# Normalization in two halves on VectorE, and the shared expert moved around the router, in a two-layer hybrid decoder step

**Trace summary.** How to read it: one execution, slowest core, us unless ns; L and a number is a source line. 1 busy time by engine, 2 the same in 40 slices (tenths; PEclk the granted TensorE clock), 3 DMA queues, 4 the chain that set the end, 5 groups by cost and what they waited for, 6 DMA issues and landing times.

```text
span 1933.9 us, 28161 instructions
## 1 busy us (share of the span) xinstructions
PE 1753.5 (91%) x11215; PEld 1002.9 (52%) x11215; DVE 662.0 (34%) x1664; ACT 354.6 (18%) x797; POOL 692.9 (36%) x754
## 2 busy tenths in 40 slices
PE   6897889899999999999679789898999999999974
PEld 3772467455555555555367336654555555555533
DVE  3873335322112312222479622631221122122216
ACT  3231322111113111111031221311111111111101
POOL 1214103345445454544112140143444545445420
PEclk9997699899999999999879788898999999999996
DMA  9447655998999999999934675589999999999943
GB/s 305 137 164 239 212 196 213 416 373 293 403 400 386 360 379 373 367 376 348 345 128 134 213 249 198 217 359 412 358 382 365 367 351 373 373 357 374 367 167 150
DMA packets 216639, 588.89 MB, mean 305 GB/s; under 512 B 67705, under 2 KB 147277, under 8 KB 162622
## 3 DMA queue, kind: packets, MB, share of 16 engines
q1 hardware_dynamic: 146224, 506.99, 68.8%
q0 software_dynamic: 67232, 79.73, 12.1%
q10 hardware_dynamic: 3054, 0.38, 0.2%
HBM read 775.22 MB, written 56.95 MB: 430 GB/s over the span
## 4 chain that ended last, share of the span: by engine, by line
PE 76%; DVE 7%; DMA 7%; issue 5%; SPq 2%; ACT 1%; another core or an unknown queue 1%; POOL 1%; POOLq 0%; DVEq 0%; ACTq 0%
PE ps L1335 35%; PE ps L1348 16%; PE ps L900 8%; PE ps L1055 4%; DMA xg<-hrows,idx_x 3%; PE ps L1235 3%; PE ps L943 2%; DMA ypart<-yrows_k 2%; PE ps L1288 1%; SPq L618 1%; PE ps L929 1%; PE ps L1318 1%; DMA vbuf<-in_cache_v 1%; DMA raw<-in_w_ada 1%
## 5 line engine op out<-in xcount | busy, mean ns | idle before, releaser
L1335 PE MATMUL ps<-raw,xTs 128*64 128x256 f32 x6144 | 745.8, 394 | 1.7 <-ACT xTs L1600 1.4
L1335 PEld LDWEIGHTS ps<-raw,xTs 128*64 128x64 f32 x6144 | 419.5, 136 | 268.8 <-issue 37.8
L849 POOL DMA_INDIRECT yrows_k<-ytok,idx_y x192 | 195.8, 1020 | 522.0 <-DVE ytok L2019 478.0
L1348 PE MATMUL ps<-dn,scratch 128*64 128x512 f32 x1536 | 361.9, 592 | 3.3 <-issue 1.8
L2013 DVE TENSOR_TENSOR scratch<-scratch,ps 128x128 f32<-128x128 f32 x192 | 55.1, 287 | 764.4 <-ACT scratch L1622 658.6
L842 POOL DMA_INDIRECT xg<-hrows,idx_x x192 | 198.1, 1032 | 113.9 <-issue 57.7
L2019 DVE COPY ytok<-ps 128x512 f32<-128x512 f32 x192 | 132.7, 691 | 163.7 <-PE ps L1348 116.2
L1348 PEld LDWEIGHTS ps<-dn,scratch 128*64 128x64 f32 x1536 | 108.3, 135 | 147.2 <-issue 112.7
L1622 ACT ACTIVATE scratch<-ps 128x128 f32<-128x128 f32 x192 | 53.2, 277 | 688.5 <-PE ps L1335 634.0
L1600 ACT ACTIVATE xTs<-ps 128x512 f32<-128x512 f32 x192 | 114.4, 597 | 350.5 <-PE ps L900 318.6
L900 PEld LDWEIGHTS ps<-cst,xg 128*128 128x128 f32 x768 | 81.8, 142 | 171.2 <-issue 146.1
(11 more groups left out here) (372 smaller groups left out, 1462.4 us busy)
## 6 DMA issues: line engine op xcount, KB each, us to landing
raw<-in_exp_w_gate SPq DMA_DIRECT2D x128, 1024.0 KB
raw<-in_exp_w_up SPq DMA_DIRECT2D x128, 1024.0 KB
dn<-in_exp_w_down SPq DMA_DIRECT2D x128, 1024.0 KB
wide<-in_w_ada SPq DMA_DIRECT2D x32, 1024.0 KB, 7.7
wide<-in_w_in SPq DMA_DIRECT2D x16, 1024.0 KB, 8.5
ypart<-yrows_k SPq DMA_DIRECT2D x16, 1024.0 KB, 11.8
raw<-in_w_ada SPq DMA_DIRECT2D x14, 1024.0 KB
kbuf<-in_cache_k POOLq DMA_DIRECT2D x32, 256.0 KB, 3.3
```

The costliest lines, as they stand in the source:

```text
L849: pool.indirect_dma_start(yrows_k.rearrange("t (h d) -> (t h) d", h=2), bass.IndirectOffsetOnAxis(ap=idx_y[:, b:b + 1], axis=0), ytok[n % ...
L1335: ins = mm(ps[64 * h:64 * h + 64, 2 + n % 2, 0:256], xTs[n % 2][:, k % 4, 64 * (k // 4):64 * (k // 4) + 64], w[:, k, h], start=k == 0, sto ...
L1348: ins = mm(ps[64 * h:64 * h + 64, 5 + n % 2, :], actT[:, n % 2, 64 * j:64 * j + 64], dn[n % NDOWN][:, j, 512 * h:512 * h + 512], start=j = ...
```

**Timings so far.**

| | us |
|---|---|
| the profiled execution's own time | 1935.61 |
| its span in the trace | 1933.9 |
| TensorE matmuls busy | 1753.5 (91%) |
| VectorE busy | 662.0 (34%) |
| ScalarE busy | 354.6 (18%) |
| GpSimd busy | 692.9 (36%) |
| chain that ended last: TensorE's share | 76% |
| chain that ended last: VectorE's share | 7% |
| shared down-projection, layer 0 (L1318, 318.11 to 327.18) | 9.07 |
| final norm's scaling on VectorE (L1682, 8 operations) | 3.32 |
| one expert step, from one gate_up to the next | 6.19 |

**Computes.**

```python
def rmsnorm(x, g):
    y = x * lax.rsqrt(jnp.mean(x * x, axis=-1, keepdims=True) + EPS)
    return y * g

for l in range(DEPTH):                                   # DEPTH = 2
    h = rmsnorm(x, norm1_g[l]) * (1.0 + sc1) + sh1
    proj = h @ w_in[l]
    ...                                                  # pooling, attention, state space
    x = x + g1 * (mix @ w_out[l])
    h2 = rmsnorm(x, norm2_g[l]) * (1.0 + sc2) + sh2
    # moe_ffn(h2): 64 experts, 8 chosen per token by sigmoid scores within 4 of 8 groups
    routed = sum_over_chosen_experts(gate * (silu(h2 @ wg[e]) * (h2 @ wu[e])) @ wd[e])
    shared = (silu(h2 @ sg) * (h2 @ su)) @ sd
    x = x + g2 * (routed + shared)
y = rmsnorm(x, final_g)
```

**Modification.** In the norm, ScalarE's shift is gone. VectorE multiplies `xT` by the reciprocal root for all tokens in two wide operations, one for each half of the chunks; then, half by half, it scales and shifts the prompt's columns with one operation a chunk, and the samples' columns with one multiplication and one addition a half. TensorE is released once a half, not once a chunk. In layer 0 the first norm's wide operations run before the modulation is ready. In the MoE part TensorE does all four shared chunks before the counting of places, and the shared down-projection before the table; VectorE multiplies the shared activations before it waits for the places. Two small operations that make the gather and scatter indices change order.

```diff
-            for k in range(KD):
-                W(h_ready, KD + 1 + k)
+                if k % (KD // 2) == 0:
+                    W(h_ready, 3 + k // (KD // 2))
                 ins = mm(ps[0:NE, 5, 0:T], rw[:, k, :], hT[:, k, :], start=k == 0, stop=k == KD - 1)
...
-                if f in (1, 3):
+                if f == 1:
                     ins.then_inc(sh_made.sem, 1)
-                if f == 0:
-                    W(chosen_ready)
-                    ...
-                    ins.then_inc(places_made.sem, 1)
-
-            for t in range(3):
-                n = P if t < 2 else NS
-                W(picks_ready, t + 1)
-                ...
-                ins.then_inc(table_made.sem, 1)
+            ins.then_inc(sh_made.sem, 1)
+
+            W(chosen_ready)
+            ...
+            ins.then_inc(places_made.sem, 1)
 
             W(sh_act)
             ...
                 ins.then_inc(sh_down.sem, 1)
+
+            for t in range(3):
+                n = P if t < 2 else NS
+                W(picks_ready, t + 1)
+                ...
+                ins.then_inc(table_made.sem, 1)
...
-        def shift(layer, first, c0):
-            for k in range(KD):
-                se.wait_ge(h_scaled.sem, h_scaled.by(layer, first + k + 1))
-                act_(hT[:, k, 0:NP_], hT[:, k, 0:NP_], ACT.Identity, bias=modT[:, c0 + k, 0:1]).then_inc(h_ready.sem, 1)
...
+        halves = [slice(0, KD // 2), slice(KD // 2, KD)]
         def norm_root(wait_sum, bank, var_done, wait_sd):
             ...
             chain(v.reciprocal(rstd[:, :], rstd[:, :]))
-        def norm_scale(A, B, done):
-            if B is None:
-                for k in range(KD):
-                    stt(hT[:, k, :], xT[:, k, :], A[:, k:k + 1], rstd[:, :], ALU.mult, ALU.mult).then_inc(done, 1)
-                return
-            hs_ = hT[:, :, NP_:T]
-            chain(tt(hs_, xT[:, :, NP_:T], rstd[:, NP_:T].unsqueeze(1).to_broadcast([P, KD, NS]), ALU.mult))
-            chain(tt(hs_, hs_, A[:, :, 1:NC], ALU.mult))
-            tt(hs_, hs_, B[:, :, 1:NC], ALU.add)
-            for k in range(KD):
-                stt(hT[:, k, 0:NP_], xT[:, k, 0:NP_], A[:, k, 0:1], rstd[:, 0:NP_], ALU.mult, ALU.mult).then_inc(done, 1)
+            return [chain.mark(tt(hT[:, ks, :], xT[:, ks, :], rstd[:, :].unsqueeze(1).to_broadcast([P, KD // 2, T]), ALU.mult))
+                    for ks in halves]
+        def norm_scale(scaled, A, B, done):
+            for ks, link in zip(halves, scaled):
+                chain.wait(link)
+                if B is None:
+                    for k in range(ks.start, ks.stop):
+                        ins = ts(hT[:, k, :], hT[:, k, :], A[:, k:k + 1], None, ALU.mult)
+                else:
+                    decode = chain.mark(tt(hT[:, ks, NP_:T], hT[:, ks, NP_:T], A[:, ks, 1:NC], ALU.mult))
+                    for k in range(ks.start, ks.stop):
+                        ts(hT[:, k, 0:NP_], hT[:, k, 0:NP_], A[:, k, 0:1], B[:, k, 0:1], ALU.mult, ALU.add)
+                    chain.wait(decode)
+                    ins = tt(hT[:, ks, NP_:T], hT[:, ks, NP_:T], B[:, ks, 1:NC], ALU.add)
+                ins.then_inc(done, 1)
...
             v.memset(masked[:, :, :], 0.0)
             dve.sem_inc(params_free, 1)
+            W(sh_silu)
+            W(sh_made, 2)
+            tt(act_sh[:, :, :], act_sh[:, :, :], ps[:, 2:4, 0:T], ALU.mult).then_inc(sh_act.sem, 1)
             W(places_made)
...
-            W(sh_silu)
-            W(sh_made, 2)
-            tt(act_sh[:, :, :], act_sh[:, :, :], ps[:, 2:4, 0:T], ALU.mult).then_inc(sh_act.sem, 1)
             W(table_made, 3)
             chain(ts(idx_f, table, 1.0 / TOPK, PAD / TOPK - 0.4375, ALU.mult, ALU.add))
+            ts(idx_y[:, :], table, 2.0, cst[:, K_Y:K_Y + 1], ALU.mult, ALU.add)
             chain(ts(idx_f, idx_f, ROUND, ROUND, ALU.add, ALU.subtract))
             ts(idx_x[:, :], idx_f, 2.0, half[:, 1:2], ALU.mult, ALU.add).then_inc(rows_ready.sem, 1)
-            ts(idx_y[:, :], table, 2.0, cst[:, K_Y:K_Y + 1], ALU.mult, ALU.add)
```

More of the change, by code:

```diff
@@ L409, in program @@
     sd_ready = sig("sd_ready", 2)
-    h_scaled, h_ready = sig("h_scaled", 2 * KD), sig("h_ready", 2 * KD)
+    h_ready = sig("h_ready", 4)
     proj_made = sig("proj_made", PROJ)
@@ L1052, in _ @@
                 for k in range(KD):
-                    if i == 0:
-                        W(h_ready, 1 + k)
+                    if i == 0 and k % (KD // 2) == 0:
+                        W(h_ready, 1 + k // (KD // 2))
                     ins = mm(ps[:, i % 2, 0:T], w[:, k, P * (i % 2):P * (i % 2) + P], hT[:, k, :],
@@ L1288, in _ @@
                     ins = mm(ps[:, f, 0:T], w[:, k, P * (f % 2):P * (f % 2) + P], hT[:, k, :], start=k == 0, stop=k == KD - 1)
-                if f in (1, 3):
+                if f == 1:
                     ins.then_inc(sh_made.sem, 1)
-                if f == 0:
-                    W(chosen_ready)
[L1293 to L1299, removed]
-                    ins.then_inc(places_made.sem, 1)
-            for t in range(3):
-                n = P if t < 2 else NS
-                W(picks_ready, t + 1)
-                for k in range(TOPK):
-                    ins = mm(ps[:, 6, 256:256 + BLOCKS], pick_a[t % 2][0:n, k, :], pick_b[0:n, t, k, :],
-                             start=t + k == 0, stop=(t, k) == (2, TOPK - 1), skip_group_check=True)
-                ins.then_inc(table_made.sem, 1)
+            ins.then_inc(sh_made.sem, 1)
+            W(chosen_ready)
+            before = cst[:, K_BEFORE:K_BEFORE + P]
+            for t in range(4):
+                dst = ps[:, 6, NE * t:NE * t + NE]
+                for u in range(min(t, 2) + 1):
+                    ins = mm(dst, before if u == t else ones, chosen[:, u, :], start=u == 0, stop=u == t, skip_group_check=True)
+                if t == 3:
+                    ins = mm(dst, ones[0:NS, :], chosen[0:NS, 2, :], start=False, stop=True, skip_group_check=True)
+            ins.then_inc(places_made.sem, 1)
             W(sh_act)
@@ L1319, in _ @@
                 ins.then_inc(sh_down.sem, 1)
+            for t in range(3):
+                n = P if t < 2 else NS
+                W(picks_ready, t + 1)
+                for k in range(TOPK):
+                    ins = mm(ps[:, 6, 256:256 + BLOCKS], pick_a[t % 2][0:n, k, :], pick_b[0:n, t, k, :],
+                             start=t + k == 0, stop=(t, k) == (2, TOPK - 1), skip_group_check=True)
+                ins.then_inc(table_made.sem, 1)
             def turn_x(n):
@@ L1390, in _ @@
         sum_squares(0, squares_1, DEPTH, sumsq.sem)
-        pe.wait_ge(h_ready.sem, h_ready.by(DEPTH, KD))
+        pe.wait_ge(h_ready.sem, h_ready.by(DEPTH, 2))
         for t in range(3):
@@ L1488, in _ @@
                 root()
-            shift(layer, 0, 0)
             rows_to = [(rowsP[:, 0, :], ps[:, 7, :]), (rowsP[:, 1, :], ps[:, 7, :]), (rowsS[:, 0:512], ps[0:NS, 0, :]),
@@ L1590, in _ @@
             W(var_ready, 2)
-            root()
-            shift(layer, KD, 24)
+            act_(rstd[:, :], rstd[:, :], ACT.Sqrt).then_inc(sd_ready.sem, 1)
             def copy_x(n):
@@ L1809, in _ @@
         prepare_angle(0)
-        norm_root(lambda: dve.wait_ge(sumsq.sem, sumsq.by(0, 1)), 3, var_ready.sem,
+        scaled = norm_root(lambda: dve.wait_ge(sumsq.sem, sumsq.by(0, 1)), 3, var_ready.sem,
                            lambda: dve.wait_ge(sd_ready.sem, sd_ready.by(0, 1)))
@@ L1821, in _ @@
             if layer > 0:
-                norm_root(lambda: W(sumsq, 1), 0, var_ready.sem, lambda: W(sd_ready, 1))
-            norm_scale(scA[:, 0], modT[:, 0:8, :], h_scaled.sem)
+                scaled = norm_root(lambda: W(sumsq, 1), 0, var_ready.sem, lambda: W(sd_ready, 1))
+            norm_scale(scaled, scA[:, 0], modT[:, 0:8, :], h_ready.sem)
             if layer == 0:
@@ L2007, in _ @@
             W(out_added, KD)
-            norm_root(lambda: W(sumsq, 2), 4, var_ready.sem, lambda: W(sd_ready, 2))
-            norm_scale(scA[:, 1], modT[:, 24:32, :], h_scaled.sem)
+            norm_scale(norm_root(lambda: W(sumsq, 2), 4, var_ready.sem, lambda: W(sd_ready, 2)), scA[:, 1], modT[:, 24:32, :], h_ready.sem)
             def activate(n):
@@ L2185, in _ @@
             dve.sem_inc(x_ready.sem, 1)
-        norm_root(lambda: dve.wait_ge(sumsq.sem, sumsq.by(DEPTH, 1)), 0, var_ready.sem,
+        scaled = norm_root(lambda: dve.wait_ge(sumsq.sem, sumsq.by(DEPTH, 1)), 0, var_ready.sem,
                            lambda: dve.wait_ge(sd_ready.sem, sd_ready.by(DEPTH, 1)))
-        norm_scale(finalg, None, h_ready.sem)
+        norm_scale(scaled, finalg, None, h_ready.sem)
     for cm in reversed(ctx_list):
```

**Predicted.** The prediction took TensorE to bound the kernel, the chain of waits being 76% its own. Its terms summed as 2 x (4.9 + 1.5) + 6 + 1.2 - 0.2 = 19.8 us, so 1955 us, range 1946 to 1962.

**Effect.** New time over old: 1.0107, so slower.

The kernel after takes 1956.29 us, the median of 4 runs (1954.2 to 1957.7), beside 1935.55 us before in the same comparison. The ratio is 1.0107, with a 95% interval of 1.0092 to 1.0124: slower by 20.7 us (17.8 to 24.0). The profiled execution's span went from 1933.9 to 1955.4 us.

A forecast was written before the change was run, and what follows sets the result against it.

The forecast's parts named there:

- The norms: Both second norms and layer 1's first: TensorE starts 2.0 us later, 6 us in all; final norm plus 1.2 us.
- The later first turn: Routing in each layer: places come later, the gather stands in the open, first turn 4.9 us later besides the norm.
- The gather's start to the first turn: After the routing: the gather's start and landing, some 4.5 us, stand in the open, from near 327.4 to near 331.9.
- the clock's 1.5 us per layer: At the wait for the first gather: TensorE's idle time costs clock, an estimated 1.5 us a layer.
- the 0.2 us forecast as a gain in layer 0's first norm: Layer 0's first norm gains about 0.2 us, its wide part being done early.
- The other side: Expert steps: weight transfers pace them, giving the later start back; gather within 2 us; near 1932 us; chance of faster 0.04.

**Why the sum was right and one step of it wrong.**

**The main cause.** TensorE works in program order, and the change took its shared-expert work from where it covered the latency of others, and delayed its release after the norms. It idled 5.91 us for the first gather of rows in layer 0 and 6.04 us in layer 1, where it had idled none; and behind three norms its first matmul came 2.2 to 2.6 us later. The kernel became 20.7 us slower, ratio 1.0107 (1.0092 to 1.0124). With the new norm alone it was 9.3 us slower (5.6 to 13.2), with the new order alone 9.5 (6.0 to 13.0); the two add up to 18.8 of the 20.7.

**The norms: the size held.** The forecast was 2.0 us later at three norms and 1.2 at the final one. From the sum of squares to the logits the traces show 2.25 and 2.24 us more, and 2.55 us at layer 1's first norm; at the final one the time from the start of VectorE's scaling to the first transpose grew from 3.38 to 4.63 us, so by 1.25. The reason was the one given, two wide multiplications and four scalings ahead of the release. With each half's multiplication moved directly ahead of its own scaling the logits came 1.2 us later instead of 2.25, and the kernel was only 2.5 us slower (0 to 5.2). The wide operation was priced from 2.28 us for 2048 columns; the two took 2.43 us. The Trainium skill, "VectorE: DVE Perf Modes", in "The TRN2 errata", gives (columns + 151) / 0.96 ns for a float32 addition of two tensors, an estimate of 1257 ns for 1056 columns; the trace shows 1254 ns for this multiplication, so it agrees.

**A small cost left out: the logits.** TensorE idled 6.91 us ahead of the router's logits and not 4.66, and they took 6.75 us, not 5.86. The granted clock by stretch shows it lower there, and the second stretch shows that clock is also given back (us, five engines' busy time, granted clock, DMA share, GB/s; first before, then after):

```profile
281.00:290.00 9.00, 8.74 (x38) 5.35 (x38) 3.35 (x16) 6.92 (x12) 0.24 (x1) 0.76 0.39 135
298.00:309.00 11.00, 11.00 (x44) 9.06 (x44) 9.76 (x26) 0.61 (x1) 0.00 (x0) 0.84 0.65 273
327.00:342.00 15.00, 14.17 (x113) 8.26 (x113) 6.20 (x16) 3.27 (x8) 9.66 (x9) 1.00 0.74 270
```

```profile
281.00:290.00 9.00, 6.79 (x17) 3.53 (x18) 3.66 (x13) 0.00 (x0) 0.00 (x0) 0.54 0.38 135
298.00:309.00 11.00, 11.00 (x51) 9.41 (x50) 1.21 (x9) 0.61 (x1) 0.00 (x0) 1.00 0.74 288
327.00:342.00 15.00, 8.41 (x44) 5.01 (x44) 5.69 (x7) 0.60 (x1) 9.30 (x8) 0.55 0.26 81
```

These stretches are fixed in time, while the work moved and idle time counts in them. Over the work itself the mean clock was 0.64 of the full one before and 0.55 after in the logits; 1.00 in the first shared chunk and 0.86 in the other three before, and 1.00 in all four after (14.41 us together, before 3.73 and 12.64); and 1.00 before and 0.62 after in the first gate_up. The means lie between the two levels, 1.2 and 2.4 GHz. The logits do not simply follow the idle time: with each half's multiplication ahead of its own scaling they came after 5.86 us of it and took 5.62 us. The Trainium skill, "TensorE: Matmul & The Clock Gate", in "What's actually happening", names these two states and says that activity releases the throttle; the logits and the first gate_up, at 0.55 and 0.62 behind 6.91 and 5.91 us of waiting, agree. What lowered the clock in the three shared chunks before, which stood behind only 0.54 us of idle time and the counting of places, no run here shows.

**The later first turn: near as a net.** The forecast put the first turn (TensorE's transpose of the first gathered rows) 4.9 us later per layer, besides the norm. It came 7.08 us later in layer 0; less the 2.25 of the norm, and 0.09 by which this trace ran ahead, that is 4.92, and 5.05 in layer 1. Of the 4.92, 0.89 is the logits' clock; the other 4.03 hold a saving that was not forecast, the shared chunks' 1.96 us (14.41 against 3.73 + 12.64), so the bare waits are larger than the net. The routing alone thus cost 4.0 us and not 4.9, and the logits made up the difference, so the net came close in part by luck. The gather's start to the first turn was forecast at 4.5 us and took 3.96. The Trainium skill, "DMA: Bandwidth & Descriptors", in "Anatomy of one DMA — SWDGE (gpsimd) path", gives 2.0 us and bytes / 436 GB/s, by estimate 2.6 us for the 256 KB of one gather (four turns of 128x128 float32); here issuing the first one alone took 2.31 us, and the measured 3.96 decides.

**Neither move was the culprit by itself.** With the places late but the table ahead of the down-projection, the kernel was 10.5 us slower (6.6 to 14.5); with only the table late, 10.3 (6.4 to 14.1); with both, 9.5 (6.0 to 13.0). The times do not part the three; the traces do: the first turn came 7.22 and 5.54 us later in the two layers with late places alone, 5.58 and 5.55 with the late table alone, and 3.38 and 3.53 with both. Before, the three later shared chunks lay beside VectorE's routing and the down-projection beside the gather. Late places take the first cover away, a late table the second; together the down-projection at least covers half of the routing (7.39 of 14.0 us).

**The step that failed: the clock's 1.5 us per layer.** The forecast added 1.5 us a layer for the lower clock after TensorE's idle time, as a lasting loss, with no row behind the figure. The loss came, and larger: the first gate_up took 5.97 us, not 3.84, and the second began 10.11 us later than before, 3.03 more than the first turn. But it did not last. At the last step of layer 0 TensorE was only 6.26 us behind; in layer 1 it was 23.83 us behind at the second gate_up and 19.83 at the last. Before, TensorE had waited for a later gather, and run slowly behind it (timeline before):

```profile
337.78 1.00 POOL L842 DMA_INDIRECT xg<-hrows,idx_x  x1 [0.30 <-issue]
...
353.83 1.11 PE L900 MATMUL ps<-cst,xg 128*128 128x128 f32 x4 [2.48 <-DMA xg<-hrows,idx_x]
...
355.09 4.71 PE L1335 MATMUL ps<-raw,xTs 128*64 128x256 f32 x32
```

After, the same gather was issued at 347.30 and its turn came at 361.40 with no wait, and the step's gate_up took 3.84 us:

```profile
347.30 1.00 POOL L842 DMA_INDIRECT xg<-hrows,idx_x  x1 [0.30 <-issue]
...
361.40 0.66 PE L900 MATMUL ps<-cst,xg 128*128 128x128 f32 x4
...
362.10 3.84 PE L1337 MATMUL ps<-raw,xTs 128*64 128x256 f32 x32
```

From the first turn to the last step the stage did not grow: 0.82 us less in layer 0 and 1.13 less in layer 1, where the forecast had 1.5 more in each: some 5 us too much in all (1.5 + 0.82 + 1.5 + 1.13). A second trace of the unchanged kernel had 0.56 and 1.08 more there, so the last microsecond of this is not certain, but against either trace no lasting loss is left. In that second trace TensorE stood idle 1.13 us at the same place of layer 0, and not 2.48, and no slow gate_up followed: how much can be absorbed there moves from execution to execution.

**So the nearness of the sum was partly luck.** The stages that the change touches grew by 6.35 and 6.16 us from the second norms through the steps, 2.55 in layer 1's first norm and 1.67 in the last norm, 16.7 us where the forecast had 19.8. The middle of layer 1, in which nothing was changed, took 4.36 us more in this trace, and 3.15 more in a second trace of the unchanged kernel. In this trace it filled the place of the clock that was not lost. The 16.7 us lie below the 17.8 at which the measured interval begins, so a part of the loss lies outside what these stages show in these two executions, and its cause stays open. The unchanged kernel's own median also moved, from 1935.55 us in the comparison of the change to 1936.84 (23 runs) and 1937.88 (13 runs) in later ones. Of the 0.2 us forecast as a gain in layer 0's first norm no trace says anything, since the projection's start moves by more from execution to execution.

**The other side did not come, or only in part.** The forecast's rival was that the weight transfers pace the steps and give the late start back. In both layers most of the late start stayed to the last step: 6.26 us of 7.08 in layer 0, and in the later steps the starts keep the spacing of 6.19 us. What came of it is the later wait for a gather: there 3.1 us of the lag went in each layer (from 10.11 to 7.01, and from 23.83 to 20.75).

**What to carry to other kernels.**

When an engine works in program order, price independent work by the latency that it covers where it stands: ask of each wait of the others (the selection, the routing, the gather) which work lies beside it, and which will after the move. Count a delay up to the next place where the engine already waited before, as part of it can be absorbed there, and read the gap at the last step, not at the first. When a wide operation feeds a release in parts, put each part's work directly ahead of its own release.

**What was not expected.**

A change ahead of one stage moved the clock of a later one: with the new norm alone, TensorE idled 2.25 us longer ahead of the logits, and the three shared chunks took 10.95 us at a clock of 1.00 instead of 12.64 at 0.86, which gave back 1.65 of the 2.8 us that the norm and the logits had lost in layer 0. The low clock can also just move on: with the norm by halves the three chunks of layer 1 took 10.95 us too, but the down-projection behind them 9.79 us instead of 9.07, and the stretch gave back only 0.06 us. And a gather of 256 KB can stand for 16 us between issue and use: before, the one issued at 337.78, behind five loads of expert weights that GpSimd had issued, was used at 353.83, and from 330 to 360 us the DMA share was 0.97. After, the first one, at a share of 0.04, took 3.96.
